# Reordering the sample's chain ahead of the first expert list, and the schedule of the first 32 gathers, in a one-core hybrid decoder step

## Chip, cores and metric

One NeuronCore of a Trainium2 chip runs the whole kernel in one launch. The metric is the device time of one execution in microseconds (us), the median of several runs. Times given for instructions are from one profiled execution and count from its span's start.

## What is computed

One layer of a decoder for two groups that share weights: a prompt of 256 rows (tiles A and B of 128) and a sample of 32 rows (tile C, with 16 meta rows beside it). Cut to what matters here:

```
h  = rms_norm(x) ; z = h @ w_in          # q,k,v | gla q,k,v,g | gate_a | gate_b
ya = window_attention(z) ; yb = gated_linear_attention(z)
m  = sigmoid(gate_a) * (ya @ w_branch_a) + sigmoid(gate_b) * (yb @ w_branch_b)
x  = x + m @ w_out
hb = rms_norm(x)
q  = hb @ w_peer_q ; s = q . sub_keys     # 8 heads, two halves of 128 keys
sv, si   = top16(s) ; cand = sv0 + sv1 ; fv, fpos = top16(cand)
act      = gelu(u[eidx] . hb) ; x = x + (softmax(fv) * act) @ v[eidx]
```

Each row picks 8 heads x 16 experts. The rows of `u` and `v` lie side by side in one table (`peer_uv`, 2048 f32 a row).

## The kernel before, in words

**Gathers.** The expert layer is 288 steps, `for q in range(NQ)`: 9 units of 32. Unit 0 is the sample, unit 1 the first head pair of tile A, units 2 to 8 the other pairs of A and B. Step q: POOL gathers 128 table rows into a buffer `uv` (L598); DVE takes the dot product with the rows that PE spread into PSUM (`dot`, L1887); ACT weighs (`weigh`: gelu, times the weight, into `wz`); PE adds the weighted `v` rows into a PSUM bank (`combine`, L1038). A gather waits for the combine that last read its buffer. Steps before `WIDER` rotate over four buffers, later ones over eight. The gather of step `WIDER` also waits until PE has done `wB3`.

**Ahead of the gathers.** PE runs a hand-written list of PSUM jobs (`psum_jobs`), each in the next of eight banks, with a fixed engine that drains it. The sample goes first: quarters of the merge (`mTq`), the output projection (`woC`), the row norm (`sqC`, then `h2q`), `hTC`, the query projection (`pqC`, `pqTC`), the scores (`psC`) against the key blocks `kbd` (transposed keys `kk0`, `kk1` that DVE copies in), 14 routing steps on DVE, and `list0`, which turns the choices into gather indices. Between them stand the state updates (`us0`, `us1`), the reads of the linear attention's states for tiles A and B (`read_states`, jobs `o0`, `o1`; `turn_read`, jobs `ybT0`, `ybT1`) and eight column blocks of gate b (`second_gate`, jobs `gr0` to `gr7`). The place of `kbd` held the sample's state `s0`; POOL clears it (`pool.memset`, L568) once all mixer outputs are written (`mixer_out`), among them that state (L509, on SP's queue).

**Inside the gather loop.** `WORK` lists pieces that PE does after combine q: `za1` to `zb7` (branch projections of the prompt, merged by DVE), `wA0` to `wB3` (output projection by quarters, L1050), `hA` (transposes), `pq1`, `ps1` (first head pair's queries and scores), `la1`, `lb1` (its two lists). A row is name, draining engine, step after which PE does it, step after whose dot it is drained, bank. `FIRST_ROUTE` says in which steps DVE routes the two heads of unit 1, half by half. `la1` opens gathers 32 to 47, `lb1` gathers 48 to 63.

**Weights.** `UNITS` is SP's list of loads: name, slot, and the job that must be filled before the load is issued. Slots 0 to 2 are `ring`, 3 to 6 are `tslot`s; some become gather buffers later.

```
RING = 3
UNITS = [("kv", 0, None), ("q", 1, None), ("vb", 2, None), ("gb", 0, "kv2"), ("qkb", 1, "qc3"), ("ga0", 2, "vbT3"),
         ("ga1", 0, "gb3"), ("gr0", 1, "qb1"), ("gr1", 2, "ga3"), ("wa", 3, "pvB"), ("wb", 4, "pvB"), ("wo0", 0, "ga7"),
         ("wo1", 5, "o2"), ("wq0", 6, "o1"), ("wq1", 0, "woC"), ("wo0b", 2, "gr7"), ("wo1b", 3, "za7")]
```

Of the kernel before, what the change touches and what calls it, by code (L numbers as in the profile page):

```python
# [106 lines left out]
def psum_jobs():  # L107
# [23 lines left out]
    jobs += [(f"gr{m}", "a") for m in range(2, 7)] + [("list0", "x"), ("gr7", "a"), ("za0", "v"),  # L131
                                                      ("zb0", "v")]
# [104 lines left out]
def hybrid_step(nc, x_prompt, x_sample, cache_k, cache_v, state_gla, meta_tokens, g_mix, w_in, w_gate_up, b_gate,  # L237
                sinks, g_gla, w_a, w_b, w_out, g_ffn, w_pq, sub_keys, peer_uv, g_final, cst_in,
                y_prompt, y_sample, nk_prompt, nv_prompt, ns_prompt, nk_sample, nv_sample, ns_sample):
    with ExitStack() as ctx:  # L240
# [372 lines left out]
        def _(pe):  # L613
# [310 lines left out]
            bank = open_("sqC")
            pe.wait_ge(c_ssq, 1)
            close(pe.matmul(bank[:, 0:1], C_("quad"), cstat[:, 0:1], start=True, stop=True))
            turn_read(A)
            turn_read(B)
            bank = open_("hTC")
            pe.wait_ge(c_normed, 1)  # L930
            for m in range(2):
                ins = pe.transpose(bank[:, m * P:m * P + P], h2q[:, m * P:m * P + P], ident)
            close(ins)
            second_gate(0)
            need(pe, "hTC")
            quarters_of("wq", "pqC", htc)
            bank = open_("pqTC")
            need(pe, "pqC")
            for b in range(2):
# [1069 lines left out]
```

## Time and profile before

| | |
|---|---|
| median of 3 runs | 1010.27 us (1008.52 to 1013.88) |
| the profiled execution, its own time | 1012.62 us |
| its span, first to last instruction | 1010.6 us |
| PE busy, share of the span | 74% |
| DVE, ACT, POOL busy | 59%, 37%, 30% |
| moved by DMA | 347.44 MB, mean 344 GB/s |
| chain that ended last: DMA, PE, DVE, issue, ACT | 37%, 30%, 14%, 11%, 7% |

A share of the whole span averages over stages with different limits, so the stages are read one by one: by the slices of the page, by stretches, by engine in order of time. A row of the time order gives start, length, engine, line, operation, output<-input with shapes, and in brackets the idle time before it and what ended that. PE rows merge several passes (xN counts passes; an f32 matmul has two). The clock of TensorE is given as a share of its full 2.4 GHz: 1.00 or, at its lower level of 1.2 GHz, 0.50.

### The profile page before, as it was taken

The page shows a single profiled execution, that of the slowest core. Times are in us where ns is not written, and L with a number is a line of the kernel's source. Part 1 is how long each engine was busy: PE and PEld are TensorE (multiplying, and loading weights), DVE is VectorE, ACT ScalarE, POOL GpSimd, SP SyncE. Part 2 cuts the span into 40 slices and gives each one's busy share as a digit, 9 for nine tenths or more (in the row PEclk, how much of TensorE's full clock was granted, in tenths as well). Part 3 has the DMA queues.
Part 4 walks back from the last instruction along what each step waited for, and adds up shares of the span by engine and source line. Part 5 has one row for each costly group of instructions (what it writes and reads, how often), then busy time and mean ns, then how long its engine had stood idle before and what let it go on. Part 6 is the DMA issues. An engine that isn't in the chain of part 4 may idle for free.

```text
span 1010.6 us, 13670 instructions
## 1 busy us (share of the span) xinstructions
PE 747.6 (74%) x4568; PEld 381.0 (38%) x4568; DVE 591.3 (59%) x1472; ACT 374.7 (37%) x1154; POOL 302.3 (30%) x322
## 2 busy tenths in 40 slices
PE   6999989798886467686786877576666666666663
PEld 5778766486564233242332432122111111111111
DVE  2132444274644668899799899956444554445453
ACT  2141533232232334543664434435333333333343
POOL 3100011012222424344243443343333333343330
PEclk9999999899998669977667657665555555555555
DMA  9923048607975699999999999999999999999994
GB/s 323 296 98 134 34 138 280 214 21 298 421 281 186 275 426 424 427 426 425 395 388 426 426 427 425 426 427 425 425 427 426 427 427 426 428 426 427 426 426 169
DMA packets 67610, 347.44 MB, mean 344 GB/s; under 512 B 8867, under 2 KB 14086, under 8 KB 30662
## 3 DMA queue, kind: packets, MB, share of 16 engines
q0 software_dynamic: 42352, 306.16, 73.0%
q1 hardware_dynamic: 25190, 40.42, 11.8%
q8 instruction: 37, 0.61, 0.2%
q14 instruction: 31, 0.25, 0.1%
HBM read 344.03 MB, written 3.54 MB: 344 GB/s over the span
## 4 chain that ended last, share of the span: by engine, by line
DMA 37%; PE 30%; DVE 14%; issue 11%; ACT 7%; POOL 0%; DVEq 0%; SPq 0%; POOLq 0%; ACTq 0%
DMA uv<-in_peer_uv,idx 32%; PE ps L644 9%; PE ps L1038 5%; DVE uv L1887 4%; DMA tslot<-in_w_out 3%; PE ps L1050 2%; PE ps L985 2%; ACT wz L1316 1%; ACT acts L1313 1%; PE ps L735 1%; PE ps L754 1%; PE ps L1015 1%; PE ps L636 1%; DMA ring<-in_w_peer_q 1%; ACT acts L1305 1%
## 5 line engine op out<-in xcount | busy, mean ns | idle before, releaser
L1887 DVE CUSTOM_DVE_ANT_0 uv<-ps,uv 128x1024 f32<-128x1024 f32 x288 | 350.7, 1221 | 192.8 <-DMA uv<-in_peer_uv,idx 181.5
L1038 PE MATMUL ps<-uv,wz 128*32 128x256 f32 x2304 | 271.9, 559 | 223.7 <-ACT wz L1316 223.5
L598 POOL DMA_INDIRECT uv<-in_peer_uv,idx x288 | 273.9, 951 | 495.0 <-PE ps L1038 420.8
L1305 ACT ACTIVATE acts<-dots 128x1 f32<-128x1 f32 x288 | 58.2, 202 | 403.6 <-DVE dots L1887 403.4
L1038 PEld LDWEIGHTS ps<-uv,wz 128*32 128x32 f32 x2304 | 54.2, 130 | 406.8 <-ACT wz L1316 392.1
L644 PE MATMUL ps<-hT,ring 128*128 128x256 f32 (+2 forms) x512 | 123.2, 399 | 0.0
L644 PEld LDWEIGHTS ps<-hT,ring 128*128 128x128 f32 x512 | 96.3, 190 | 22.5 <-issue 1.2
L1316 ACT ACTIVATE wz<-cst,acts 128x32 f32<-128x32 f32 x288 | 92.5, 321 | 9.4
L1313 ACT ACTIVATE acts<-acts,wT 128x1 f32<-128x1 f32 x288 | 84.8, 295 | 9.4
L1015 PE MATMUL ps<-hla,e 128*128 128x512 f32 x160 | 76.4, 568 | 6.9 <-DVE dots L1887 6.3
L1015 PE MATMUL ps<-hlb,e 128*128 128x512 f32 x128 | 75.3, 687 | 0.0
L1015 PEld LDWEIGHTS ps<-hla,e 128*128 128x128 f32 x160 | 31.6, 247 | 52.5 <-DVE dots L1887 27.0
L1015 PEld LDWEIGHTS ps<-hlb,e 128*128 128x128 f32 x128 | 31.0, 301 | 49.4 <-issue 48.6
L557 POOL TENSOR_TENSOR vblk<-vb,cst 32x1024 f32<-32x1024 f32 x4 | 7.5, 1886 | 140.6 <-PE ps L825 102.4
L1887 DVE DVE_READ_ACCUMULATOR2_ANT dots<- 128x1 f32 x288 | 23.9, 83 | 0.0
L1305 ACT ACT_TABLE_LOAD x15 | 19.2, 1283 | 0.3
L1050 PE MATMUL ps<-tslot,mT 128*128 128x256 f32 x64 | 18.2, 449 | 0.3 <-DMA tslot<-in_w_out 0.3
L985 PEld LDWEIGHTS ps<-hT,ring 128*128 128x128 f32 x128 | 17.3, 221 | 2.4 <-issue 2.4
L985 PE MATMUL ps<-hT,ring 128*128 128x128 f32 x128 | 18.1, 308 | 0.0
L985 PEld LDWEIGHTS ps<-hT,tslot 128*128 128x128 f32 x128 | 15.7, 204 | 2.0 <-issue 2.0
L985 PE MATMUL ps<-hT,tslot 128*128 128x128 f32 x128 | 16.5, 291 | 0.0
L1900 DVE TENSOR_TENSOR x<-x,ps 128x256 f32<-128x256 f32 x8 | 3.4, 420 | 22.4 <-PE ps L1050 22.4
(332 smaller groups left out, 754.6 us busy)
## 6 DMA issues: line engine op xcount, KB each, us to landing
ring<-in_w_in SPq DMA_DIRECT2D x8, 2048.0 KB, 9.7
uv<-in_peer_uv,idx POOLq DMA_INDIRECT x288, 14.1
ring<-in_w_out SPq DMA_DIRECT2D x2, 2048.0 KB, 18.9
tslot<-in_w_out SPq DMA_DIRECT2D x2, 2048.0 KB, 20.7
tslot<-in_w_branch_a SPq DMA_DIRECT2D x2, 1024.0 KB, 10.3
tslot<-in_w_branch_b SPq DMA_DIRECT2D x1, 2048.0 KB, 17.1
tslot<-in_w_peer_q SPq DMA_DIRECT2D x1, 2048.0 KB, 8.3
ring<-in_w_peer_q SPq DMA_DIRECT2D x1, 2048.0 KB, 10.9
```

Source lines behind the costliest of these rows:

```text
L598: pool.indirect_dma_start(uv[s][:, :], None, peer_uv, bass.IndirectOffsetOnAxis(ap=idx[:, u, at:at + 1], axis=0)).then_inc(uv_landed[s], 16)
L636: ins = pe.matmul(bank[0:r, 0:n], hT[:, k, COL[t]:COL[t] + r], w[:, k, c0:c0 + n], start=(k == 0), stop=(k == KT - 1))
L644: ins = pe.matmul(bank[0:n, 0:width], w[:, k, c0:c0 + n], hT[:, k, 0:width], start=(k == 0), stop=(k == KT - 1))
L735: ins = pe.matmul(bank[32 * c:32 * c + 32, 0:256], rows[:, k, :], w[c // 2][:, k, c0:c0 + 256], start=(k == 0), stop=(k == KT - 1))
L985: ins = pe.matmul(bank[:, hh * P:hh * P + P], w[:, k, c0:c0 + P], hT[:, k, COL[t]:COL[t] + P], start=(k == 0), stop=(k == KT - 1))
L1015: ins = pe.matmul(ps[:, 2 * (k % 2) + n, :], e8[:, v, :], rows[:, cols], start=True, stop=True)
L1038: ins = pe.matmul(ps[32 * c:32 * c + 32, bank, c0:c0 + 256], wz[q % NS], uv[s][:, D + 256 * c:D + 256 * c + 256], start=opens, stop=True, ...
L1050: ins = pe.matmul(out[:, 0:256], mT[:, k, COL[t]:COL[t] + P], w[:, k, c0:c0 + 256], start=(k == 0), stop=(k == KT - 1))
L1305: act.activation(acts[:, 0, s:s + 1], dots[:, s:s + 1], ACT.Gelu).then_inc(gelu_done, 1)
L1313: act.activation(acts[:, 1, s:s + 1], acts[:, 0, s:s + 1], ACT.Copy, scale=wT[:, u, at:at + 1]).then_inc(factored, 1)
L1316: act.activation(wz[s], C_("slots")[:, 32 * (g % 4):32 * (g % 4) + 32], ACT.Copy, scale=acts[:, 1, s:s + 1]).then_inc(wz_ready, 1)
L1887: dve.tensor_tensor_reduce(u, rows, u, 1.0, 0.0, ALU.mult, ALU.add, dots[:, s:s + 1]).then_inc(dotted, 1)
```

## The change

It moves work and renames places; the arithmetic is the same.

- The query weights are loaded into slots 1 and 2 as soon as the sample's quarter gate has read these; the two gate-b weights are loaded a second time (`gr0b`, `gr1b`), into slots 0 and 6.
- PE's order between `us1` and `list0`: keys right behind `woC`, the state reads spread between the sample's steps, all of gate b behind `psC`: five blocks before `list0`, three behind it.
- POOL clears `kbd` before the other small steps; DVE copies the keys before it keeps the reads.
- In the gather loop two branch pieces per step up to step 6, scores after step 13, the heads' routing in steps 14 to 25, `WIDER` 32 instead of 24, buffers laid elsewhere.

```diff
-    jobs += [("cza", "v"), ("czb", "v"), ("us0.0", "v"), ("us0.1", "v"), ("o0", "v"), ("mTq", "v"), ("us1.0", "v"),
-             ("us1.1", "v"), ("o1", "v"), ("woC", "v"), ("sqC", "a"), ("ybT0", "v"), ("ybT1", "v"), ("hTC", "v"), ("gr0", "a"), ("pqC", "a"), ("pqTC", "a"),
-             ("kk0", "v"), ("kk1", "v"), ("gr1", "a"), ("psC", "a")]
+    jobs += [("cza", "v"), ("czb", "v"), ("us0.0", "v"), ("us0.1", "v"), ("mTq", "v"), ("us1.0", "v"), ("us1.1", "v"),
+             ("woC", "v"), ("kk0", "v"), ("kk1", "v"), ("o0", "v"), ("sqC", "a"), ("hTC", "v"), ("o1", "v"), ("pqC", "a"),
+             ("ybT0", "v"), ("pqTC", "a"), ("ybT1", "v"), ("psC", "a")]
+    jobs += [(f"gr{m}", "a") for m in range(5)] + [("list0", "x")] + [(f"gr{m}", "a") for m in range(5, KT)]
...
-         ("wo1", 5, "o2"), ("wq0", 6, "o1"), ("wq1", 0, "woC"), ("wo0b", 2, "gr7"), ("wo1b", 3, "za7")]
+         ("wo1", 5, "o2"), ("wq0", 1, "cgr"), ("wq1", 2, "cgr"), ("gr0b", 0, "woC"), ("gr1b", 6, "o1"),
+         ("wo0b", 6, "gr7"), ("wo1b", 3, "za7")]
-WIDER = 24
+WIDER = 32
-FIRST_ROUTE = {17 + 6 * w + i: (w, steps) for w in range(2) for i, steps in enumerate(HALF_ROUTE)}
+FIRST_ROUTE = {14 + 6 * w + i: (w, steps) for w in range(2) for i, steps in enumerate(HALF_ROUTE)}
-MERGE_AT = (-1, 0, 0, 1, 1, 2, 3, 4, 5, 6, 7, 8, 9, 9)
+MERGE_AT = (-1, 0, 0, 1, 1, 2, 2, 3, 3, 4, 4, 5, 5, 6)
-WORK += [("wA0", "v", 10, 11, 7), ("wA1", "v", 11, 12, 5), ("wA2", "v", 12, 13, 6), ("wA3", "v", 13, 14, 7),
-         ("wB0", "v", 14, 15, 5), ("hA0", "a", 15, 15, 6), ("hA1", "a", 15, 15, 7), ("pq1", "a", 16, 16, 6),
-         ("ps1", "a", 16, 16, 7), ("wB1", "v", 17, 18, 5), ("wB2", "v", 19, 20, 6), ("wB3", "v", 21, 22, 5),
-         ("la1", "v", 22, 22, 7), ("lb1", "v", 28, 28, 7), 
+WORK += [("wA0", "v", 7, 8, 7), ("wA1", "v", 8, 9, 5), ("wA2", "v", 9, 10, 6), ("wA3", "v", 10, 11, 7),
+         ("wB0", "v", 11, 12, 5), ("hA0", "a", 12, 12, 6), ("hA1", "a", 12, 12, 7), ("pq1", "a", 13, 13, 6),
+         ("ps1", "a", 13, 13, 7), ("wB1", "v", 15, 17, 5), ("wB2", "v", 17, 19, 6), ("la1", "v", 19, 19, 7),
+         ("wB3", "v", 21, 23, 5), ("lb1", "v", 25, 25, 7), ("hB0", "a", 57, 57, 5), ("hB1", "a", 58, 58, 4), ("pq2", "a", 33, 34, 5),
...
-        (uv0, uv1), _ = place(ring_at + 16384, ("uv0", [P, 2 * D]), ("uv1", [P, 2 * D]))
+        (uv0, uv1), _ = place(ring_at, ("uv0", [P, 2 * D]), ("uv1", [P, 2 * D]))
-        (hlb, uv4), _ = place(ring_at + 32768, ("hlb", [P, 2, D], F32R), ("uv4", [P, 2 * D]))
+        (hlb, uv4), _ = place(t_at[3], ("hlb", [P, 2, D], F32R), ("uv4", [P, 2 * D]))
...
# POOL
+            pool.wait_ge(mixer_out, 16 * N_MIX_OUT)
+            pool.memset(kbd[:, :, :], 0.0).then_inc(zeroed, 1)
+            pool.wait_ge(c_normed, 1)
             pool.wait_ge(filled, AT["o1"] + 1)
             pool.memset(hlc[:, :].bitcast(F32), 0.0).then_inc(zeroed, 1)
-            pool.wait_ge(c_normed, 1)
...
-            pool.wait_ge(mixer_out, 16 * N_MIX_OUT)
-            pool.memset(kbd[:, :, :], 0.0).then_inc(zeroed, 1)
-                if q == 20:
+                if q == 17:
                     pool.wait_ge(rows_normed, 4)
                     high_rows(A)
```

ACT's list follows (the squares of the reads behind the sample's root, all gate blocks behind the scores), and so do the steps at which rows are normed (15 to 12), squared (14 to 11) and split (29 to 26).

**SP's queue, from the output weights to the constants `e8`** (`in_w_peer_q` the query weights, `s_98` the sample's state on its way out, `in_w_in` here the gate-b weights; - before, + changed):

```order
 L481 DMA tslot_146<-in_w_out 128x8x512
-L481 DMA tslot_147<-in_w_peer_q 128x8x512
-L481 DMA ring<-in_w_peer_q 128x8x512
+L481 DMA ring<-in_w_peer_q 128x8x512 x2
 L505 DMA out<-st 128x128 x2
 L509 DMA out<-s_98 128x8x128 x2
+L481 DMA ring<-in_w_in 128x8x512
+L481 DMA tslot_147<-in_w_in 128x8x512
 L512 DMA junk<-shape_constants 128x1024
```

The query weights keep their place in the queue but wait for an earlier job; two loads now stand between the state's write and `e8`.

**DVE around the sample's norm, before** (`h2q` normed rows, `htc` their transposes for `pqC`, `kbd` key blocks, `yb` a kept read):

```order
L1690 SCALAR_TENSOR_TENSOR h2q<-xqc,cstat,gq 128x256 [waits v_step]
L1673 TENSOR_TENSOR ybT<-ps,gate 128x4x128 [waits bank_filled] x2
L1696 COPY htc<-ps 128x256 [waits bank_filled]
L1701 COPY kbd<-ps 64x4x128 [waits bank_filled,zeroed]
L1702 COPY kbd<-ps 64x4x128
```

and in the change:

```order
L1691 SCALAR_TENSOR_TENSOR h2q<-xqc,cstat,gq 128x256 [waits v_step]
L1697 COPY kbd<-ps 64x4x128 [waits bank_filled,zeroed]
L1698 COPY kbd<-ps 64x4x128
L1701 ISA [waits bank_drained_v]
L1667 RECIPROCAL oss<-oss 128x4 [waits o_root,bank_filled]
L1669 TENSOR_TENSOR yb<-ps,oss 128x512 [waits v_step]
L1705 COPY htc<-ps 128x256 [waits bank_filled]
```

The copy of `htc` stood two operations behind `h2q`; now four key copies, which wait for POOL's memset (`zeroed`), and one kept read stand between.

**PE from the scores `psC` to the rows spread for the first dot, before** (`hT,ring` and `hT,tslot_147` gate b, `lists` list0, `yaT`, `ybT` the branch pieces za0, zb0, `hlc` the spread):

```order
L954 MATMUL ps<-kbd,qpc 32x256 x8
L644 MATMUL ps<-hT,ring 128x256 x40
L964 MATMUL ps<-cst,lists 128x16 x4
L644 MATMUL ps<-hT,ring 128x256 x8
L754 MATMUL ps<-yaT,tslot_144 128x256 x4
L754 MATMUL ps<-ybT,tslot_145 128x256 x4
L1015 MATMUL ps<-hlc,e_123 128x512 x2
```

and in the change:

```order
L952 MATMUL ps<-kbd,qpc 32x256 x8
L644 MATMUL ps<-hT,ring 128x256 x32
L644 MATMUL ps<-hT,tslot_147 128x256 x8
L962 MATMUL ps<-cst,lists 128x16 x4
L644 MATMUL ps<-hT,tslot_147 128x256 x24
L754 MATMUL ps<-yaT,tslot_144 128x256 x4
L754 MATMUL ps<-ybT,tslot_145 128x256 x4
L1014 MATMUL ps<-hlc,e_123 128x512 x2
```

Five gate blocks (40 matmuls) stand ahead of list0 in both; behind it stood one, and stand three.

## Rows read from the trace of the kernel before

**Rows 1.** The page, part 2: GB/s of DMA in 40 equal slices.

```profile
GB/s 323 296 98 134 34 138 280 214 21 298 421 281 186 275 426 424 427 426 425 395 388 426 426 427 425 426 427 425 425 427 426 427 427 426 428 426 427 426 426 169
```

**Rows 2.** Busy time by stretch: last three columns granted clock, DMA share, GB/s.

```profile
200.00:202.00 2.00, 2.00 (x24) 1.29 (x20) 0.00 (x0) 0.00 (x0) 0.00 (x0) 0.50 0.84 252
...
310.00:335.00 25.00, 18.71 (x90) 13.02 (x90) 13.06 (x43) 6.88 (x18) 2.97 (x4) 0.82 0.38 126
335.00:360.00 25.00, 7.87 (x60) 2.61 (x56) 17.39 (x58) 7.69 (x21) 11.81 (x13) 0.59 0.94 384
380.00:420.00 40.00, 29.86 (x224) 13.82 (x216) 35.92 (x108) 20.00 (x59) 16.32 (x18) 0.96 1.01 426
```

**Rows 3.** POOL in order of time: issues of gathers 0, 8, 18 and 24.

```profile
231.87 1.05 POOL L598 DMA_INDIRECT uv<-in_peer_uv,idx  x1 [20.68 <-DVE idx L1854]
...
256.40 0.94 POOL L598 DMA_INDIRECT uv<-in_peer_uv,idx  x1 [1.55 <-PE ps L1038]
...
294.37 0.94 POOL L598 DMA_INDIRECT uv<-in_peer_uv,idx  x1 [3.74 <-PE ps L1038]
...
334.87 0.94 POOL L598 DMA_INDIRECT uv<-in_peer_uv,idx  x1 [14.32 <-PE ps L1050]
```

**Rows 4.** PE, and one copy of ACT, in order of time: quarter gate to list0.

```profile
162.55 3.64 PE L735 MATMUL ps<-ring,hT 128*32 128x256 f32 x64
...
172.33 0.49 PE L898 MATMUL ps<-vb,atm 128*128 128x128 f32 x2
...
175.48 0.44 PE L918 MATMUL ps<-cst,mq 128*128 128x128 f32 x2
...
178.19 0.49 PE L898 MATMUL ps<-vb,atm 128*128 128x128 f32 x2
...
183.03 0.64 PE L735 MATMUL ps<-ring,mTc 128*32 128x256 f32 x2
...
189.30 0.35 PE L926 MATMUL ps<-cstat,cst 128*128 128x1 f32 x2 [1.24 <-ACT sgq L1253]
...
199.16 0.41 PE L735 MATMUL ps<-tslot,htc 128*32 128x256 f32 x2 [4.49 <-DMA ring<-in_w_peer_q]
...
204.63 0.38 ACT L1117 ACTIVATE pqc<-ps 128x256 f32<-128x256 f32 x1 [8.19 <-PE ps L735]
205.40 1.04 PE L946 MATMUL ps<-cst,keys 128*128 128x128 f32 x8
...
210.83 17.54 PE L644 MATMUL ps<-hT,ring 128*128 128x256 f32 x80
...
229.67 1.04 PE L964 MATMUL ps<-cst,lists 128*128 128x16 f32 x8 [1.30 <-DVE lists L1810]
```

**Rows 5.** DVE in order of time: normed rows, first key copy, first routing step.

```profile
190.18 0.48 DVE L1690 SCALAR_TENSOR_TENSOR h2q<-xqc,cstat,gq 128x256 f32<-128x256 f32 x1
...
206.11 0.68 DVE L1701 COPY kbd<-ps 64x512 f32<-64x512 f32 x1 [13.91 <-PE ps L946]
...
211.59 0.68 DVE L1740 MAX8 sv<-sc 128x8 f32<-128x128 f32 x3 [2.67 <-ACT sc L1117]
```

**Rows 6.** SP and POOL in order of time: the state's write, the memset of kbd.

```profile
190.77 4.87 SPq L509 DMA_DIRECT2D out<-s  x2
...
202.50 1.81 POOL L568 MEMSET kbd<- 128x2048 f32 x1 [10.56 <-DMA out<-s]
```

**Rows 7.** PE in order of time: combines 0, 2 and 17.

```profile
241.19 0.64 PE L1038 MATMUL ps<-uv,wz 128*32 128x256 f32 x8 [0.51 <-ACT wz L1316]
...
249.63 0.64 PE L1038 MATMUL ps<-uv,wz 128*32 128x256 f32 x8
...
308.76 1.08 PE L1038 MATMUL ps<-uv,wz 128*32 128x256 f32 x8 [1.46 <-ACT wz L1316]
```

**Rows 8.** The page, part 5: DVE's dots; and PE in order of time: quarter wB2.

```profile
L1887 DVE CUSTOM_DVE_ANT_0 uv<-ps,uv 128x1024 f32<-128x1024 f32 x288 | 350.7, 1221 | 192.8 <-DMA uv<-in_peer_uv,idx 181.5
...
318.70 5.41 PE L1050 MATMUL ps<-tslot,mT 128*128 128x256 f32 x16
```

More of the change, by code:

```diff
@@ L127, in psum_jobs @@
     jobs += [(f"up{n}", "v") for n in range(5)] + [("ga6", "a"), ("ga7", "a"), ("o2", "v"), ("cgr", "a"), ("ybT2", "v")]
[L128 to L132 removed]
+    jobs += [("cza", "v"), ("czb", "v"), ("us0.0", "v"), ("us0.1", "v"), ("mTq", "v"), ("us1.0", "v"), ("us1.1", "v"),
+             ("woC", "v"), ("kk0", "v"), ("kk1", "v"), ("o0", "v"), ("sqC", "a"), ("hTC", "v"), ("o1", "v"), ("pqC", "a"),
+             ("ybT0", "v"), ("pqTC", "a"), ("ybT1", "v"), ("psC", "a")]
+    jobs += [(f"gr{m}", "a") for m in range(5)] + [("list0", "x")] + [(f"gr{m}", "a") for m in range(5, KT)]
+    jobs += [("za0", "v"), ("zb0", "v")]
     return jobs
@@ L510, in _ @@
                                      s0[:, p]).then_inc(mixer_out, 16)
-                    sp.wait_ge(filled, AT["kk1"] + 1)
+                if unit == "gr1b":
                     sp.dma_start(e8raw, cst_in[:, CST_COLS:CST_COLS + E8_COLS]).then_inc(e8_landed, 16)
@@ L920, in _ @@
             sample_update(1)
-            read_states(B)
             need(pe, "mTq")
             quarters_of("wo", "woC", mTc)
[L924 to L939, printed above, removed]
-                ins = pe.transpose(bank[:, b * P:b * P + P], pqc[:, b * P:b * P + P], ident)
-            close(ins)
             pe.wait_ge(keys_landed, 16)
@@ L947, in _ @@
                 close(ins)
-            second_gate(1)
+            read_states(A)
+            bank = open_("sqC")
+            pe.wait_ge(c_ssq, 1)
+            close(pe.matmul(bank[:, 0:1], C_("quad"), cstat[:, 0:1], start=True, stop=True))
+            bank = open_("hTC")
+            pe.wait_ge(c_normed, 1)
+            for m in range(2):
+                ins = pe.transpose(bank[:, m * P:m * P + P], h2q[:, m * P:m * P + P], ident)
+            close(ins)
+            read_states(B)
+            need(pe, "hTC")
+            quarters_of("wq", "pqC", htc)
+            turn_read(A)
+            bank = open_("pqTC")
+            need(pe, "pqC")
+            for b in range(2):
+                ins = pe.transpose(bank[:, b * P:b * P + P], pqc[:, b * P:b * P + P], ident)
+            close(ins)
+            turn_read(B)
             bank = open_("psC")
@@ L956, in _ @@
             close(ins)
-            for mt in range(2, 7):
+            for mt in range(5):
                 second_gate(mt)
@@ L997, in _ @@
             close(spread_lists(open_("list0"), 0))
-            second_gate(7)
+            for mt in range(5, KT):
+                second_gate(mt)
             close(branch(open_("za0")[:, 0:AB], "wa", 0, yaT))
@@ L1242, in _, with read_squares @@
             act.activation(mT[:, :, :], mT[:, :, :], ACT.Sigmoid).then_inc(first_gate_ready, 1)
-            for t in (A, B):
+            act.wait_ge(x2_ready, 1)
+            act.activation(sgq[:, 0, :], xqc[:, :], ACT.Square, scale=D ** -0.5, accum_out=cstat[:, 0:1]
+                           ).then_inc(c_ssq, 1)
+            def read_squares(t):
                 bank = take(act, f"o{t}")
@@ L1251, in _ @@
                 rms(oss[:, t, 2, :], oss[:, t, 0, :]).then_inc(o_root, 1)
-            act.wait_ge(x2_ready, 1)
-            act.activation(sgq[:, 0, :], xqc[:, :], ACT.Square, scale=D ** -0.5, accum_out=cstat[:, 0:1]
-                           ).then_inc(c_ssq, 1)
             release(rms(cstat[:, 2:3], drains("sqC")[:, 0:1]), "sqC")
+            read_squares(A)
+            read_squares(B)
             def keep_second(mt):
@@ L1274, in _ @@
             ins.then_inc(h2_split, 1)
+            need(act, "ybT1")
+            keep_second(0)
+            keep_second(1)
             def list_exp(n):
@@ L1291, in _ @@
             keep_second(2)
-            keep_second(3)
             list_exp(0)
-            for mt in range(4, KT):
+            for mt in range(3, KT):
                 keep_second(mt)
@@ L1691, in _ @@
                                      op1=ALU.mult).then_inc(c_normed, 1)
-            gate_read(A)
-            gate_read(B)
-            job = "hTC"
-            bank = drains(job)[:, 0:256].rearrange("p (m c r) -> p c m r", m=2, c=4)
-            release(dve.tensor_copy(htc[:, :, :].rearrange("p (c m) r -> p c m r", m=2), bank), job)
-            dve.wait_ge(zeroed, 9)
+            dve.wait_ge(zeroed, 8)
             for i in range(2):
@@ L1705, in _ @@
             dve.engine_nop().then_inc(kbd_ready, 1)
+            keep_read(A)
+            job = "hTC"
+            bank = drains(job)[:, 0:256].rearrange("p (m c r) -> p c m r", m=2, c=4)
+            release(dve.tensor_copy(htc[:, :, :].rearrange("p (c m) r -> p c m r", m=2), bank), job)
+            keep_read(B)
+            gate_read(A)
+            gate_read(B)
             def merge(bank, side, m):
@@ L1968, in _ @@
                         drain_work(job, q)
-                if q in (29, 74):
-                    low_rows(int(q > 29))
+                if q in (26, 74):
+                    low_rows(int(q > 26))
                 routing(q)
```

21 lines of the change are left out of this document (8 added, 13 removed), and 1 row of the table MERGE_AT.

## Prediction

> **What bounds the kernel now.** The page's slices come first [rows 1]: from slice 15 to the last but one they stand at 424 to 428 GB/s, but for two of 395 and 388, and the slices before are ragged. A table of stretches makes it exact [rows 2]: 426 GB/s at 380 to 420 us, 384 at 335 to 360, 126 at 310 to 335. So from about 337 us on the kernel only moves 288 gathers of 128 rows x 2048 f32 (1.049 MB, **2.46 us** each at 426 GB/s). What it can win lies ahead of that: when the first gather starts, and how many are moved when the DMA fills up. The gather issues on POOL come next [rows 3]: the first at 231.87, number 8 at 256.40, number 18 at 294.37, and number 24 at 334.87 after 14.32 us of waiting for PE's out-projection (L1050). The reader is to see that the DMA starves because a gather needs a free buffer, a buffer needs a combine (L1038), and PE does its combines in line with its other pieces. Last, PE in front of the first list [rows 4]: the sample's chain is woC, sqC, hTC, pqC, psC, then DVE's routing and list0 at 229.67.
>
> A yardstick for both kernels: the moment the DMA fills, less 2.46 us for each gather already moved. Before, 335 to 360 lacks 42 of 426 GB/s, 2.5 us, so I count it full from 337.5 with 24 moved: 337.5 - 59.0 = **278.5**. All after it is the same work in the same order, so a change of this number is the change of the time.
>
> **Front, step by step** (times on the profile's axis).
> - PE's read of state B, 178.19 to 183.03 [rows 4], leaves the place ahead of woC. What stands before it, the second state update, waits for POOL's products and does not move. woC starts at 178.3 and takes 5.0 us as now (183.03 to 188.06, 1.24 of idle PE before sqC's 189.30): 183.2.
> - The key transposes (1.04) and the read of state A (172.33 to 175.48, 3.15) now stand between woC and sqC [rows 4]: sqC at 187.4 instead of 189.30. From sqC to the end of h2q is 1.36 us (190.66 is h2q's end, [rows 5]): 188.8 instead of 190.66. Two thirds of the first gain go here.
> - DVE now copies the keys (four of 0.68 and up from 206.11, 2.8, [rows 5]) and keeps read A before it copies hTC. These copies wait for POOL's memset of kbd, which waits for the sample's state to be written out. Before, that memset began at 202.50, 3.3 us after the last query weights had let pqC begin at 199.16, and 11.7 us after the write's issue at 190.77 [rows 4, 6]. Now the query weights are asked for when the quarter gate has read their slots, 162.55 + 3.64 = 166.2 [rows 4], behind the output weights. Four loads of 2.10 MB, 4.92 us each, end at 182.2 or later; the write needs the same 3.3 us behind them, the memset 1.81: 187.3. If instead the write takes its 11.7 us from an issue at some 179.1, the memset ends at 192.6. I take 189, nearer the first, since the weights are now asked for 13 us ahead of the write. Copies to 191.8, 1.3 us for keep and hTC copy (0.69 for 512 columns as the key copy, 0.2, 0.4): 193.1; PE's read B after hTC ends at 192.6 to 194.2. **pqC starts at 193.7** instead of 199.16; the 4.49 us wait for weights and the gate before it are gone.
> - pqC took 5.4 (199.16 to ACT's copy at 204.63, [rows 4]), at a granted clock of 0.50 after that wait [rows 2]; as many matmuls took 3.64 for the quarter gate [rows 4]. No such wait is left: 3.7, upper end 5.4. It ends at 197.4.
> - From pqC's end to the first MAX8 (211.59, [rows 5]) were 6.96 us. Keys (1.04) and a gate (17.54 / 5 = 3.51) leave; two half transposes of the reads (0.52 each) come in, part of them beside ACT's copies. I take 3.7: routing starts at 201.1, **10.5 us earlier**; with both upper ends above, 5.
> - Routing to list0 keeps its 18.1 us. Five gates on PE, 17.5 us from 200.3, end at 217.9, just ahead of list0 at 219.2. The gate weights are loaded a second time, two loads of 4.92, behind woC (some 184) and behind read B's last use (some 197); gate 4 needs the second at 214. PE's own gates are the cover, and without it they cost up to 9.8.
>
> **From list0 to the full queue.**
> - Two more gates (7.0 us) stand between list0 and the first combine: 241.19 [rows 7] - 10.5 + 7.0 = 237.7. The four gathers issued at 221.4 have long landed: the DMA idles here where it was full.
> - A round with two branch pieces costs 4.22 us (241.19 to 249.63 is two, [rows 7]). The pieces of PE up to the scores are those it did before within combines 0 to 17 (241.19 to 308.76, 67.6 us); now 14 rounds hold them, so three combines (0.57) and one spread (0.75) less: 65.1. Combine 14 at 302.8: scores 6 us earlier, with three gathers (7.4 us) fewer done.
> - Gathers 24 to 31 no longer wait for wB3 but have four buffers. Seventeen rounds lead to combine 31. Their DVE work is 17 x 1.3 for the dots [rows 8], 18 for two heads' routing (as 211.59 to list0), 4 for low rows and drains, 2.4 for the two lists: 46 us, **2.7 a round** as a floor; the DMA's floor is 2.46. The ceiling is the pace of gathers 8 to 18, where PE filled every round: (294.37 - 256.40) / 10 = **3.8** [rows 3]. I take **3.1**, nearer the floor, because only three PE pieces of weight are left in these rounds and DVE takes two of them in two rounds later instead of one.
> - Combine 31 at 302.8 + 52.7 = 355.5. Then four more buffers open within 7 us and the DMA is full, 33 moved: 355.5 - 81.2 = **274.3** against 278.5.
>
> Sum: **-4.2 us**. The front gives 10.5, the two gates and the narrow stretch take 6.3 back. The profiled execution took 1012.62 (span 1010.6, 2 us around it); it becomes 1008.4. The median of before is 1010.27, 2.35 below it: 1006.1, I say **1006**.
>
> **A rule weighed.** The last out-projection quarters took up to 5.41 us each, in a stretch whose mean granted clock was 0.82 [rows 2, 8]; a gate of as many matmuls takes 3.51 at full clock, so three quarters lose up to 5.7. The new rounds 14 to 31 have such quarters with gaps between. I leave this off the path, since DVE no longer stops for them; on it, the sum is +1.5 and the time 1011.8. The Trainium skill, Perfetto Trace Analysis, section Matmul Optimizations, says that the matmul engine scales its power with utilization and wants matmuls back to back in batches. By that rule the sparse rounds are a loss by design and the sum is the +1.5; the trace agrees on the clock and leaves open whether it is on the path.
>
> **Rivals.** A measurement tells about 0.5% (5.05 us: below 1005.2, above 1015.3) from no change.
> 1. Forecast, 1006, own range 1002 to 1010. Chance 0.45.
> 2. The narrow stretch runs at DVE's floor, 2.7 a round: 6.8 us earlier, 999. For: after the scores PE has little to do. Against: DVE must wait for landings too. 0.16.
> 3. The front gives only 5: the state's write lands late behind the weights and pqC runs at half clock. Then 1006 + 5.5 = 1011.5. For: the memset's wait of 10.56 us for this very write [rows 6]. Against: the 13 us above. 0.14.
> 4. Slower: four buffers hold the pace at 3.8 up to combine 31, since each gather's issue follows the combine four back, its landing, a dot and the weighing. Combine 31 at 367.4, 11.9 later than forecast: 1018. It decides from 3.35 a round, where the gain is used up, and is over 0.5% from 3.65. For: gathers 8 to 18. Against: PE was full there. 0.16.
> 5. The quarters at low clock lie on the path: 1011.8. For: the clock of 0.82 there [rows 2]. Against: they are taken in two rounds later. 0.09.
>
> **Numbers.** Faster by over 0.5%: rival 2 and 0.22 of the forecast, 0.38. Slower: nearly all of rival 4, 0.15. Same: the rest, 0.47. The range 998 to 1017 takes in both unknown ends of the front and rounds of 2.7 to 3.75, and leaves out the outer parts of rivals 2 and 4.
>
> **What would show it.** list0 near 219 (right front) or 224 (rival 3). First combine near 238, 18.5 us behind list0. Combine 14 near 303. Gather 24 issued some 10 us earlier than 334.87, with no wait for L1050, and gather 32 only at about 348. Between list0 + 14 and the first combine DMA far below 400 GB/s. POOL's memset of kbd before 190. Wrong is the forecast if the scores come late (front) or if the rounds from 14 to 31 average under 2.8 or over 3.4.

## The result, and the profile after

The change takes 1012.8 us (median of 20 runs, 1010.11 to 1019.92), the kernel before, run beside it, 1010.11 us in as many runs (1007.4 to 1014.24). The ratio is **1.0040**, interval 1.0026 to 1.0054: by the ratio some 4 us slower, where 4.2 us less were forecast. The profiled execution of the change took 1017.38 us (span 1015.5), 4.8 more than that of before.

The page of the change, part 2, GB/s in 40 slices (answers to [rows 1]):

```profile
GB/s 311 300 103 130 37 139 341 247 93 327 357 244 248 290 384 425 427 385 410 418 396 425 425 427 426 427 425 426 425 425 427 427 427 426 428 426 427 426 427 168
```

The hole of before (186, 275) is shallower (248, 290), but five slices in a row, the tenth to the fourteenth, now stand at 244 to 357, and the full rate comes a slice later, in the sixteenth. The table of stretches says the same (answers to [rows 2]; last three columns clock, DMA share, GB/s):

```profile
176.00:189.00 13.00, 12.02 (x88) 5.34 (x88) 1.80 (x3) 1.34 (x3) 0.88 (x1) 0.61 1.00 348
189.00:200.00 11.00, 9.84 (x69) 5.75 (x72) 5.07 (x11) 3.48 (x20) 3.81 (x4) 0.69 0.48 185
310.00:335.00 25.00, 18.01 (x97) 12.21 (x96) 16.80 (x57) 8.52 (x24) 5.66 (x6) 0.74 0.79 286
335.00:360.00 25.00, 10.38 (x81) 3.30 (x79) 17.16 (x40) 8.51 (x24) 7.76 (x9) 0.66 0.79 281
```

From 310 to 335 us it moves 286 GB/s instead of 126, from 335 to 360 only 281 instead of 384, at a clock of 0.66.

POOL of the change in order of time, gathers 0, 18, 24 and 32 (answers to [rows 3]):

```profile
226.12 1.05 POOL L598 DMA_INDIRECT uv<-in_peer_uv,idx  x1 [15.65 <-DVE idx L1857]
...
305.81 0.96 POOL L598 DMA_INDIRECT uv<-in_peer_uv,idx  x1 [4.56 <-PE ps L1037]
...
328.62 0.94 POOL L598 DMA_INDIRECT uv<-in_peer_uv,idx  x1 [3.77 <-PE ps L1037]
...
355.56 0.94 POOL L598 DMA_INDIRECT uv<-in_peer_uv,idx  x1 [0.31 <-issue]
```

Gather 24 goes out 6.3 us earlier than before (some 10 were forecast) and, as forecast, no longer waits for an output quarter. But gather 32 comes only at 355.56: eight gathers in 26.94 us, 3.37 each, where the full DMA needs 2.46.

PE of the change, from the second state update to the first combine (answers to [rows 4, 7]):

```profile
176.98 3.68 PE L887 MATMUL ps<-vblk,ke 32*64 32x512 f32 x8 [3.56 <-issue]
...
180.59 0.64 PE L735 MATMUL ps<-ring,mTc 128*32 128x256 f32 x2
...
186.66 0.38 PE L735 MATMUL ps<-ring,mTc 128*32 128x256 f32 x2
...
186.99 1.09 PE L926 MATMUL ps<-cst,keys 128*128 128x128 f32 x8
...
190.96 0.38 PE L931 MATMUL ps<-cstat,cst 128*128 128x1 f32 x2
...
197.71 4.75 PE L735 MATMUL ps<-ring,htc 128*32 128x256 f32 x64
...
223.91 1.04 PE L962 MATMUL ps<-cst,lists 128*128 128x16 f32 x8 [1.30 <-DVE lists L1813]
...
242.34 0.64 PE L1037 MATMUL ps<-uv,wz 128*32 128x256 f32 x8 [0.51 <-ACT wz L1319]
```

Where read A stood, PE now idles 3.56 us. Behind the hole the state update takes 3.68 us (1.93 before) and woC starts at 0.64 us for two passes and ends at 0.38: the granted clock of 176 to 189 us is 0.61, a mean of its lower level and, in woC's last part, the full one. list0 comes 5.8 us earlier than before, the first combine 1.15 later.

DVE of the change, then POOL and SP (answers to [rows 5, 6]):

```profile
191.87 0.48 DVE L1691 SCALAR_TENSOR_TENSOR h2q<-xqc,cstat,gq 128x256 f32<-128x256 f32 x1
192.28 0.68 DVE L1697 COPY kbd<-ps 64x512 f32<-64x512 f32 x1
...
196.01 0.42 DVE L1705 COPY htc<-ps 128x256 f32<-128x256 f32 x1
...
205.84 0.29 DVE L1743 MAX8 sv<-sc 128x8 f32<-128x128 f32 x1 [1.11 <-ACT sc L1116]
```

```profile
189.34 1.80 POOL L562 MEMSET kbd<- 128x2048 f32 x1 [12.46 <-DMA out<-s]
```

```profile
181.41 1.62 SPq L509 DMA_DIRECT2D out<-s  x2
```

The state is written out from 181.41, and the memset behind it ends at 191.14. The key copies start 1.1 us after that, at 192.28, right behind h2q, which ends at 192.35; DVE copies htc at 196.01, behind the keys.

PE in the stretch with four buffers, combines 14 and 31 and the three late output quarters; then DVE at the drains of the first and the last:

```profile
304.32 0.64 PE L1037 MATMUL ps<-uv,wz 128*32 128x256 f32 x8 [0.99 <-ACT wz L1319]
...
307.65 6.16 PE L1049 MATMUL ps<-tslot,mT 128*128 128x256 f32 x16
...
314.74 3.72 PE L1049 MATMUL ps<-tslot,mT 128*128 128x256 f32 x16
...
329.77 5.35 PE L1049 MATMUL ps<-tslot,mT 128*128 128x256 f32 x16
...
362.45 1.08 PE L1037 MATMUL ps<-uv,wz 128*32 128x256 f32 x8
```

```profile
313.85 0.42 DVE L1904 TENSOR_TENSOR x<-x,ps 128x256 f32<-128x256 f32 x1 [3.67 <-PE ps L1049]
...
335.15 0.42 DVE L1904 TENSOR_TENSOR x<-x,ps 128x256 f32<-128x256 f32 x1 [2.86 <-PE ps L1049]
```

Rounds 14 to 31 take (362.45 - 304.32) / 17 = 3.42 us each. DVE stops 3.67 and 2.86 us for the quarters that take 6.16 and 5.35 us, and not for the one that takes 3.72.

### The profile page after: what moved, and what is told of

Read it like the earlier page. It is cut to its first block, busy times and chain, and to the rows that moved or that the text cites. A ratio compares the mean times of both kernels' runs of the same rounds, so it can differ in the third digit from the quotient of the medians.

```text
span 1015.5 us, 13674 instructions
## 1 busy us (share of the span) xinstructions
PE 761.2 (75%) x4568; PEld 384.4 (38%) x4568; DVE 591.4 (58%) x1472; ACT 375.0 (37%) x1154; POOL 302.9 (30%) x322
## 4 chain that ended last, share of the span: by engine, by line
DMA 34%; PE 31%; DVE 16%; issue 11%; ACT 7%; POOL 0%; SPq 0%; DVEq 0%; POOLq 0%; ACTq 0%
DMA uv<-in_peer_uv,idx 33%; PE ps L644 10%; DVE uv L1891 5%; PE ps L1037 5%; PE ps L1049 3%; PE ps L754 2%; ACT wz L1319 1%; PE ps L735 1%; ACT acts L1316 1%; PE ps L983 1%; PE ps L636 1%; DVE pick L1788 1%; DVE pick L1791 1%; DVE eij L1793 1%; ACT acts L1308 1%
## 5 line engine op out<-in xcount | busy, mean ns | idle before, releaser
L1037 PE MATMUL ps<-uv,wz 128*32 128x256 f32 x2304 | 278.2, 572 | 210.4 <-ACT wz L1319 209.6
L644 PE MATMUL ps<-hT,ring 128*128 128x304 f32 (+2 forms) x448 | 108.8, 402 | 0.0
L644 PEld LDWEIGHTS ps<-hT,ring 128*128 128x128 f32 x448 | 84.2, 190 | 21.1 <-issue 1.2
L1014 PE MATMUL ps<-hla,e 128*128 128x512 f32 x160 | 81.1, 600 | 14.7 <-DVE dots L1891 14.7
L1014 PEld LDWEIGHTS ps<-hla,e 128*128 128x128 f32 x160 | 33.7, 263 | 63.3 <-DVE dots L1891 38.1
L983 PEld LDWEIGHTS ps<-hT,ring 128*128 128x128 f32 x256 | 33.5, 215 | 5.3 <-issue 5.3
L983 PE MATMUL ps<-hT,ring 128*128 128x128 f32 x256 | 35.0, 302 | 0.0
L1049 PE MATMUL ps<-tslot,mT 128*128 128x256 f32 x128 | 33.8, 424 | 0.3 <-issue 0.3
L1049 PEld LDWEIGHTS ps<-tslot,mT 128*128 128x128 f32 x128 | 26.6, 214 | 8.4 <-issue 2.0
L754 PE MATMUL ps<-ybT,tslot 128*128 128x256 f32 x64 | 15.0, 386 | 0.0
L754 PE MATMUL ps<-yaT,tslot 128*128 128x256 f32 x64 | 14.9, 384 | 0.0
## 6 DMA issues: line engine op xcount, KB each, us to landing
tslot<-in_w_branch_a SPq DMA_DIRECT2D x2, 1024.0 KB, 10.5
```

The costliest lines, as they stand in the source:

```text
L644: ins = pe.matmul(bank[0:n, 0:width], w[:, k, c0:c0 + n], hT[:, k, 0:width], start=(k == 0), stop=(k == KT - 1))
L754: ins = pe.matmul(out, w[:, j, mt * P:mt * P + P], rows[:, j, 0:AB], start=(j == 0), stop=(j == 3))
L983: ins = pe.matmul(bank[:, hh * P:hh * P + P], w[:, k, c0:c0 + P], hT[:, k, COL[t]:COL[t] + P], start=(k == 0), stop=(k == KT - 1))
L1014: ins = pe.matmul(ps[:, 2 * (k % 2) + n, :], e8[:, v, :], rows[:, cols], start=True, stop=True)
L1037: ins = pe.matmul(ps[32 * c:32 * c + 32, bank, c0:c0 + 256], wz[q % NS], uv[s][:, D + 256 * c:D + 256 * c + 256], start=opens, stop=True, ...
L1049: ins = pe.matmul(out[:, 0:256], mT[:, k, COL[t]:COL[t] + P], w[:, k, c0:c0 + 256], start=(k == 0), stop=(k == KT - 1))
```

## The experiments

Ratios are to the kernel before, run on the same chip beside each, and need not equal the quotient of the two medians. The numbers of list0, the first combine and the like are each from one profiled execution.

**Each half of the change alone.** The front of the change with the loop of before:

```diff
-MERGE_AT = (-1, 0, 0, 1, 1, 2, 2, 3, 3, 4, 4, 5, 5, 6)
+MERGE_AT = (-1, 0, 0, 1, 1, 2, 3, 4, 5, 6, 7, 8, 9, 9)
-FIRST_ROUTE = {14 + 6 * w + i: (w, steps) for w in range(2) for i, steps in enumerate(HALF_ROUTE)}
+FIRST_ROUTE = {17 + 6 * w + i: (w, steps) for w in range(2) for i, steps in enumerate(HALF_ROUTE)}
-WIDER = 32
+WIDER = 24
...
```

(Left out: the rows of WORK from wA0 to lb1 and the steps of norms, squares and splits, all as before.)

> The change's front (loads, order ahead of list0, buffers) with the gather loop of before: its work rows, routing from step 17, wider ring at 24. Theory A (the front is worth nothing because PE is busy from the gates on: list0 5.8 us earlier, two gates of 3.5 later; the loss is all in rounds 14 to 31 with four buffers): first combine within 1 us of 242, combine 17 near 310, 1010 to 1011.5, ratio 0.999 to 1.001. Theory B (the front itself loses, by half clock in us1 and woC and by the second loading of the gate weights): 1013 or more, ratio 1.003 and over. Theory C (forecast's front): faster by 3 or more.

0.9998 (0.9973 to 1.0023), 1009.83 us; first combine 241.03. The loop of the change behind the front of before (the same diff the other way round):

> The front of before with the changed loop: two branch pieces up to step 6, scores after 13, routing from 14, four buffers up to gather 32. Theory A: the loss is here, combine 31 some 58 us after combine 14, 1012.5 to 1015, ratio 1.003 to 1.005. Theory B: the loop costs nothing or gains, 1008 to 1010.5. The two parts add up if this ratio times that of the front alone gives 1.004.

1.0045 (1.0024 to 1.0066), 1014.75 us. The product, 1.0043, is the change. So, to within some 2.5 us, the front is worth nothing by itself and the loss is in the loop: theory A.

**The eight buffers.** One number of the change, then the last quarter two steps earlier as well:

```diff
-WIDER = 32
+WIDER = 24
```

> The changed kernel with the wider ring from gather 24 again instead of 32: gather 24 then waits for wB3, done at 335.1 in the changed kernel, and gathers 25 to 31 follow without waiting for a combine. Theory A (four buffers starve the DMA): full from some 337 with 24 moved, as before: 337 - 59.0 = 278, about 4 us better than the change: 1008 to 1010. Rival D (DVE's work in rounds 14 to 31 sets the pace, buffers do not matter): 1012 to 1014 as the change.

1.0016 (0.9998 to 1.0034), 1009.83 us. The median lies inside what A expected, but the ratio stands for 1011.9 us, at rival D's edge: 2.4 us less than the change, not much over what the two intervals leave open. This run does not decide between the two.

```diff
-WIDER = 32
+WIDER = 24
-         ("wB3", "v", 21, 23, 5), ...
+         ("wB3", "v", 19, 21, 5), ...
```

> As the run before it, and wB3 done after combine 19 and drained at 21 instead of 21 and 23. Theory A: wB3 ends near 328, gather 24 goes out near 329 as it does in the changed kernel, and the DMA is full from 331 with 24 moved: 331 - 59.0 = 272, some 10 us better than the change: 1001 to 1005. Rival D: 1011 to 1014.

0.9962 (0.9941 to 0.9983), 1005.83 us: just outside A's range and far from rival D's, 8 us less than the change and faster than before. Both kernels have the change's front.

**The quarters themselves.** The change, with wB1, wB2 and wB3 cut to the first of their eight steps:

```diff
+                last = 0 if t == B and i > 0 else KT - 1
-                for k in range(KT):
+                for k in range(last + 1):
...
```

> The changed kernel, four buffers up to gather 32, with wB1, wB2 and wB3 cut to the first of their eight steps (this leaves out seven eighths of three output quarters of tile B). Theory H (in rounds 14 to 31 the quarters lie on the path after all, 6.16, 3.72 and 5.35 us, at low clock and through DVE's waits for their drains): combine 31 near 355, 3.0 to 3.1 us a round, some 5 to 7 us less than the change: 1006 to 1008. Rival I (four buffers and routing set the pace without them): 3.3 us a round or more, 1010.5 to 1013.

0.9982 (0.9957 to 1.0006), 1007.45 us: 5.8 us less than the change (2.8 either way), theory H. PE of this run:

```profile
300.47 0.64 PE L1037 MATMUL ps<-uv,wz 128*32 128x256 f32 x8 [1.01 <-ACT wz L1320]
...
354.36 1.08 PE L1037 MATMUL ps<-uv,wz 128*32 128x256 f32 x8
```

Combine 14 to 31 takes 53.89 us instead of 58.13, 3.17 a round instead of 3.42. (The first combine, at 238.48, also came 3.9 us earlier than in the profile of the change, behind the same front: single executions differ by as much.) So the quarters lie on the path, with 4.2 us in these rounds; and without them four buffers still don't reach 2.7. What part of it is the low clock shows in the profile of the run with only WIDER changed. Up to the first quarter its order of work is the change's, and so are the pauses just ahead of that quarter (1.0 and 1.7 us), but the quarter ran at full clock. PE, then DVE:

```profile
305.93 3.72 PE L1049 MATMUL ps<-tslot,mT 128*128 128x256 f32 x16
```

```profile
309.69 0.42 DVE L1904 TENSOR_TENSOR x<-x,ps 128x256 f32<-128x256 f32 x1 [0.79 <-PE ps L1049]
```

DVE stops 0.79 us for it instead of 3.67 (the run with wB3 earlier has 3.72 and 0.79 us too): 2.9 us of that stop are the low clock's, on the quarter and the combine ahead of it.

**Where the quarters and the new buffers go.** Quarters directly behind the scores, eight buffers from gather 20:

```diff
-WIDER = 32
+WIDER = 20
...
-("wB1", "v", 15, 17, 5), ("wB2", "v", 17, 19, 6), ("la1", "v", 19, 19, 7), ("wB3", "v", 21, 23, 5)
+("wB1", "v", 14, 16, 5), ("wB2", "v", 15, 17, 6), ("wB3", "v", 16, 18, 5), ("la1", "v", 19, 19, 7)
```

> The changed kernel with wB1, wB2, wB3 after combines 14, 15, 16 (drained two rounds later) and the wider ring from gather 20. Theory A (what counts is how much is moved when the eight buffers open): wB3 ends near 316, the DMA is full from 317.5 with 20 moved: 317.5 - 49.2 = 268, against some 274 for wB3 after 19: 999 to 1002. Rival D (DVE's routing of the first head is held up by the late combines, and its dots set the pace): first list la1 later than 328 and 1005 or more.

0.9952 (0.9933 to 0.9971), 1005.14 us: gather 20 went out at 316.76 as forecast, but it is only 5 us below before, where 8 to 11 were expected. Rival D does not fit either: the time is its, but the first list came at 323.24, not after 328. Two more with the branch pieces as before (scores after 16, WIDER 24), the quarters after 17, 18, 19; one behind the front of the change, one as a single edit of before:

> The change's front with the loop of before (one branch piece in most rounds, scores after step 16, routing from 17), the wider ring at 24, and wB1, wB2, wB3 after combines 17, 18, 19 in place of 17, 19, 21. Theory A: PE reaches the scores at the same time as with two pieces, but with three more gathers moved; wB3 ends near 323, full from 325 with 24 moved: 325 - 59.0 = 266: 997 to 1001, faster than wB3 after 19 with two pieces (1005.8). Rival F (one piece or two makes no difference, since the two runs with wB3 after 21 were equal): 1004.5 to 1007.

> The kernel of before with one edit: wB2 and wB3 after combines 18 and 19 in place of 19 and 21. Theory A: gather 24 waits for wB3 14.3 us in before; the two quarters come some 9 to 12 us earlier, so 7 to 11 us less: 999 to 1003, and within 1.5 us of the same loop behind the change's front. Rival D (DVE sets the pace): 1008 to 1011.

0.9973 (0.9953 to 0.9993) and 0.9983 (0.9962 to 1.0003), 1007.14 and 1008.92 us: theory A missed both; the first lies at the edge of rival F, the second in rival D's range. POOL of the first, gathers 24 and 27, shows why:

```profile
321.26 0.94 POOL L599 DMA_INDIRECT uv<-in_peer_uv,idx  x1 [3.27 <-PE ps L1038]
...
335.55 0.94 POOL L599 DMA_INDIRECT uv<-in_peer_uv,idx  x1 [3.76 <-PE ps L1038]
```

With `q % 8`, gathers 24 to 27 fall on the four old buffers and wait for combines 20 to 23; the new four are first used by gather 28. Another rotation:

```diff
-    return q % 4 if q < WIDER else q % NS
+    return q % 4 if q < WIDER else (q + 4) % NS
```

> The version with one piece in most rounds and wB1 to wB3 after combines 17 to 19, with another rotation: gathers 24 to 27 take the four new buffers, where they had taken the four old ones and had waited for combines 20 to 23 (issued 321.26, 325.86, 330.85, 335.55). Theory A (the new buffers opened at gather 28, not at wB3): gathers 24 to 27 within 5 us behind wB3's end near 320, full from 322.5 with 24 moved = 263.5 against some 268: 4 us less than without, ratio to before 0.992 to 0.995. Rival D (DVE's pace counts, not the buffers): 0.996 to 0.999 as without.

0.9938 (0.9914 to 0.9962), 1003.47 us: as A expected, by the ratios 3.5 us less than with the old rotation (3.1 either way). Its gathers 24 and 27:

```profile
323.52 0.94 POOL L599 DMA_INDIRECT uv<-in_peer_uv,idx  x1 [2.68 <-PE ps L1050]
...
327.27 1.24 POOL L599 DMA_INDIRECT uv<-in_peer_uv,idx  x1 [0.30 <-issue]
```

**The front.** Read A back in PE's hole, first with two pieces per round (on the run with wB3 after 19), then on the run with the other rotation:

```diff
             sample_update(0)
+            read_states(A)
             bank = open_("mTq")
...
-            read_states(A)
             bank = open_("sqC")
...
```

> The version with the wider ring at 24 and wB3 after combine 19, and PE's read of state A back between the two state updates, where the change left PE 3.56 us of idle time. Theory A (PE is the bound from here to the first combine, so a hole that is filled is a gain): woC no later than 179, first combine some 3 us earlier (238 instead of 241.1), 1002 to 1003.5. Rival E (the hole only moves: PE comes to the same low clock later, or DVE's and ACT's order eats it): first combine within 1 us of 241, 1005 to 1006.5.

> The run before it and the read of state A back between the state updates. Theory A: some 2 to 3 us less again, as it was with two pieces per round: ratio to before 0.989 to 0.993. Rival E: no less than without it.

(ACT's squares and DVE's kept read of A go back with it.) 0.9931 (0.9907 to 0.9955) and 0.9926 (0.9902 to 0.9950), 1003.93 and 1003.19 us: against the same loops without it 3.1 and 1.2 us less by the ratios, within what the intervals leave open. The first combine came at 239.44 for 241.10 and at 238.86 for 242.67. PE of the first of them, then its DVE:

```profile
180.19 0.64 PE L735 MATMUL ps<-ring,mTc 128*32 128x256 f32 x2 [1.84 <-DVE mTc L1682]
```

```profile
178.90 0.18 DVE L1667 RECIPROCAL oss<-oss 128x4 f32<-128x4 f32 x1 [5.68 <-ACT oss L1120]
...
179.72 0.41 DVE L1682 COPY mTc<-ps 128x256 f32<-128x256 f32 x1
```

The hole is filled, yet woC starts where it did: its input mTc now waits on DVE behind the kept read. Also tried on this front: the scores after the quarters, so that eight buffers open at gather 20.

> As the run before it, but the output quarters wB1 to wB3 after combines 15 to 17, ahead of the first head pair's scores (after 18), routing from 19, eight buffers from gather 20. Theory A (what counts is when the eight buffers open, and routing has time until gather 32 is due): wB3 ends near 307, full from 309 with 20 moved: 309 - 49.2 = 260, the lowest of all: ratio 0.985 to 0.990. Rival G (the first lists come too late for gather 32, due at 309 + 12 x 2.46 = 338): la1 later than 338 and 0.993 or more.

0.9930 (0.9903 to 0.9957), 1003.53 us: rival G in time and kind, though the first list came at 335.59, before the 338 that it named. Gather 20 went out at 311.27, but gather 32 waited for the list, and a second hole opened behind (333 GB/s from 360 to 380 us, against 427 before; the run with the other rotation has one too, 369):

```profile
337.67 0.94 POOL L599 DMA_INDIRECT uv<-in_peer_uv,idx  x1 [5.09 <-DVE idx L1881]
```

Next, mTc ahead of the kept read (PE turns mTq, then reads A; DVE keeps A behind mTc), with one piece per round and, as the second, with two:

> As the run with the other rotation and read A between the state updates, but PE turns the merged quarters first and DVE copies them (mTc) ahead of the kept read A. Theory J (that copy held woC): woC starts at 178.3 to 178.8 instead of 180.20, list0 near 217, first combine near 237, ratio 0.989 to 0.992. Rival E (the front's gain does not reach the end, since DVE's routing and lists from 335 on take over): woC as in J, but 0.992 to 0.994. Rival K (PE's low clock only starts earlier): woC starts earlier and ends no earlier than 186, first combine at 238.5 or later.

> The changed loop (two pieces per round, scores after 13) with wB1 to wB3 after 14 to 16 and the wider ring from 20, and the front of the run before it. Against the same loop with the change's front (0.9952): Theory J 3 to 4 us less, 0.991 to 0.992, first combine near 237. Rival E: 0.994 to 0.9955.

0.9934 (0.9911 to 0.9958) and 0.9929 (0.9901 to 0.9957), 1004.29 and 1004.59 us; first combines 240.74 and 242.84. Theory J had woC nearly right (179.79 for 178.3 to 178.8, at full clock) and the rest wrong; in time the first is rival E's, the second lies between J and E. PE and DVE of the first:

```profile
179.79 0.41 PE L736 MATMUL ps<-ring,mTc 128*32 128x256 f32 x2
...
195.44 5.42 PE L736 MATMUL ps<-ring,htc 128*32 128x256 f32 x64 [5.88 <-DVE htc L1706]
```

```profile
192.06 0.68 DVE L1699 COPY kbd<-ps 64x512 f32<-64x512 f32 x1 [6.01 <-POOL kbd L563]
...
194.96 0.42 DVE L1706 COPY htc<-ps 128x256 f32<-128x256 f32 x1
```

woC runs at full clock and ends at 183.5, and pqC then waits 5.88 us for htc, which DVE copies behind the keys, which wait for the memset, which waits for the state's write. So the last edit turns that order round, in the same loop and in the change's own:

```diff
+            job = "hTC"
+            bank = drains(job)[:, 0:256].rearrange("p (m c r) -> p c m r", m=2, c=4)
+            release(dve.tensor_copy(htc[:, :, :].rearrange("p (c m) r -> p c m r", m=2), bank), job)
             dve.wait_ge(zeroed, 8)
             for i in range(2):
                 job = f"kk{i}"
...
```

(PE's key transposes move behind hTC with it.)

> As the run with mTc first, and PE's hTC ahead of the keys, DVE's htc ahead of the key copies. Theory L (the state's write, by the memset of kbd, held htc and pqC): pqC starts near 190 instead of 195.44, psC near 196, list0 near 216, first combine near 236 instead of 240.74, ratio 0.989 to 0.991. Rival E (lists and DVE's routing from 335 on bound the end): first combine as in L, but ratio 0.992 to 0.994. Rival M (psC waits for the key copies anyway and comes no earlier than 200): list0 not before 220.

> The change with its own loop (four buffers to gather 32) and this front: read A between mTq and the second state update, mTc first, htc ahead of the keys. Theory L: list0 near 216 to 217, first combine 5 to 6 us earlier than the change's 242.34, and the time 4 to 6 us less than the change: ratio 0.998 to 1.000. Rival E: 1.002 to 1.004 although the first combine comes earlier.

**0.9878** (0.9847 to 0.9909), 998.61 us, and 0.9961 (0.9940 to 0.9983), 1007.86 us. PE of the first; then PE of the second, combines 0, 14 and 31:

```profile
188.99 3.66 PE L736 MATMUL ps<-ring,htc 128*32 128x256 f32 x64
...
216.29 1.04 PE L963 MATMUL ps<-cst,lists 128*128 128x16 f32 x8
...
234.73 0.64 PE L1038 MATMUL ps<-uv,wz 128*32 128x256 f32 x8 [0.52 <-ACT wz L1320]
```

```profile
237.27 0.64 PE L1037 MATMUL ps<-uv,wz 128*32 128x256 f32 x8 [0.51 <-ACT wz L1319]
...
299.24 0.64 PE L1037 MATMUL ps<-uv,wz 128*32 128x256 f32 x8 [1.00 <-ACT wz L1319]
...
357.48 1.08 PE L1037 MATMUL ps<-uv,wz 128*32 128x256 f32 x8
```

pqC starts at 188.99 instead of 195.44 and takes 3.66 us instead of 5.42; the first combine comes 6 us earlier, the time is 5.7 less by the ratios (4 either way). With the change's own loop the first combine is 5.1 us earlier than in the change, combine 31 5.0 (357.48 against 362.45), the time 7.9 by the ratios (intervals of about 1.4 and 2.2 us each way), more than the 4 to 6 expected: theory L, and the gain comes through both loops. The first of the two is the best version found, 12 us faster than before: one branch piece in most rounds, wB1 to wB3 after 17 to 19, eight buffers from gather 24 in the other rotation, this front.

## Why the prediction was wrong

**The mechanism** stood in the main: list0 earlier, more PE work behind it, gather 24 no longer behind wB3, the full queue later. The terms of the sum did not. At combine 31, forecast 355.5 and measured 362.45, they can be read apart: the first combine is 4.6 us late (242.34 for 237.7), the rounds to combine 14 took 3.1 less than counted (61.98 for 65.1), rounds 14 to 31 took 5.4 more (58.13 for 52.7). That is 7.0 of the 9.0 us between the forecast -4.2 and the +4.8 of the two profiled executions (+4.0 by the ratio). The 3.1 us were luck: six profiles with this loop show 61.97 to 61.99 there, and nothing in the forecast said why.

**The front, forecast -10.5.** In eight profiled executions with the change's front unaltered, list0 came at 220.05 to 224.23, on average 221.8, against 229.1 in three with the front of before: 7.3. In the change's own profile it is 5.8, near the 5 of rival 3. The failed step is "pqC starts at 193.7": it started at 197.71, and at 194.95 to 198.71 in the eight. htc was ready at 196.43 instead of 193.1, because the key copies ahead of it started at 192.28 instead of 189. Two chains end close together there. The memset, by which the forecast went, ended at 191.14, 2.1 us late. h2q ended later still, at 192.35 instead of 188.8, since a second step failed: "woC starts at 178.3 and takes 5.0". Taking read A out left a hole, the update behind it ran 1.75 us longer, woC started at 180.59 and took some 1.4 longer. In this profile read B, at the low clock, then ended last of all, at 197.7.

Taking one chain away leaves the other: with woC on time the keys waited 6.01 us for the memset, and pqC stood hardly earlier (195.44, and 195.85 in the run with only WIDER changed). That this order of copies held the sample's chain is shown by turning it round with woC on time; with the late woC it was not tried. With both put right and the change's own loop, the first combine came at 237.27, where the forecast has 237.7, and the time is 3.9 us below before, where it has 4.2; the loop's two misses, -3.1 and +5.5 us, are in that run too.

**list0 to the first combine, +7.0,** was right: 18.4 us for 18.5 in the profile of the change, 19.1 on average in those eight. Against a front of 7.3 it leaves nothing: the first combine came at 240.9 on average, 240.6 with the front of before. The gates as cover for the second loads held: the five gates ran from 205.08 to 222.6 (14.08 and 3.62 us) without a wait.

**Rounds 14 to 31 at 3.1** is the third failed step; at 3.42 they passed the break-even of 3.35 that rival 4 named. Its working took DVE as free of the quarters, "since DVE no longer stops for them". It does stop, 3.67 and 2.86 us in the profile of the change: from the end of dot 15 DVE is at the drain of wB1 in 4.5 us, while combine 15 and the quarter, both at the low clock, take PE 7.2 us (306.64 to 313.81). The quarters cost 4.2 us in these rounds, and without them 3.17 a round is near the pace that the forecast had. So rival 5 happened, on top of the front's loss of 3 (on average) to 5 us (in the profile), where rival 3 had 5.5. Rival 5's price of 5.7 was for three quarters at the low clock; two ran at it, 2.4 and 1.6 us over the 3.72 of the third. That the time fell by 5.8 when the quarters were cut does not confirm the 5.7: it was the quarters that were cut, not their low clock.

**The rule weighed** was weighed the wrong way. In the change wB1 and wB3 took 6.16 and 5.35 us at a mean granted clock of 0.74 (310 to 335 us). In the run with the other rotation the same three quarters stand one per round directly behind the scores, where PE has no pause, and took 3.72 us each. The Trainium skill, Perfetto Trace Analysis, section Matmul Optimizations, says to run matmuls back to back in batches, since the engine scales its power with utilization. The traces agree, and by that rule the sum would have been +1.5. But the pauses alone do not settle the clock: of five profiles with the same pauses ahead of wB1, three show it slow (6.16 to 6.28 us) and two at full clock (3.72).

**What stays open.** Opening the buffers at gather 20 gave less than the yardstick said (5 for 8 to 11 us). The run with the scores last shows DVE's lists as one bound behind it, but not that it is the only one. The yardstick also took all that follows the full queue as equal, and single profiles differ there. Behind combine 31 the profile of the change loses another 2.0 us (1.2 by the ratio): it moves 404 GB/s from 360 to 380 us where before has 427, and 408 for 418 from 420 to 500. The run with only WIDER changed has 425 from 420 to 600, where before has 418 and 414. What brings these dips was not traced.

## What to carry to other kernels

When a piece is moved off a chain, look at what now stands ahead of each of its steps on every engine, the copies included: here copies of keys that wait for a DMA write came to stand ahead of the query projection's input, and with the other chain (woC) on time, taking that input out from behind them brought 5.7 us, more than the whole change cost. Work put into a stretch that is to become sparse should be costed at the slow clock's price and with the wait for its drain on the path. With a ring that grows, the first gathers after the growth must take the new buffers.
